# LayerNorm sums of squares from pairs added on GpSimd, and statistics one instruction later

### What does this kernel compute?

```python
def _layer_norm(x, g, b):
    mu = jnp.mean(xf, axis=-1, keepdims=True)
    var = jnp.mean(jnp.square(xf - mu), axis=-1, keepdims=True)
    y = (xf - mu) * lax.rsqrt(var + LN_EPS) * g + b
...
  h = x * (1 + scale1) + shift1
  [q | k | v | p] = h @ w_in[l]
  ...                                   # attention group and pooling group
  x = LayerNorm(alpha * x + gate1 * (concat(attn, pool) @ w_out[l]))
  h = x * (1 + scale2) + shift2
  x = LayerNorm(alpha * x + gate2 * ConvFFN(h))
```

### What does the change do?

ScalarE writes the squares of two neighbouring pieces as f32 into the halves of a buffer `y2`, GpSimd adds the halves into one bf16 tile, and TensorE sums that with one matmul instead of two, four pieces behind the projection instead of three. Pieces 22 and 23 of every `proj_ln`, and pieces 0 to 7 where `which` is 2, keep the squares in bf16 and one matmul each (`alone`). At p = 10 and 18 ScalarE now squares piece p before it takes the moments, and VectorE makes residual p before the variance. One line that adds the event name `ysqp` is left out here.

```diff
@@ -237,6 +237,12 @@
         lnq = [carve(512, F32) for _ in range(2)]
         ybf = [carve(256, BF16) for _ in range(3)]
         ysq = [carve(256, BF16) for _ in range(3)]
+        y2 = [carve(1024, F32) for _ in range(2)]
+        ysq1 = [carve(256, BF16) for _ in range(3)]
+
+        def alone(which, p):
+            return p >= NP - 2 or which == 2 and p < 8
+
 
         S = {n: Ev(nc, st, known, n) for n in EVENTS}
         x_ld = {sg: [Ev(nc, st, known, 'x_ld_%s%d' % (sg, c)) for c in range(8)] for sg in 'PS'}
@@ -398,6 +404,9 @@
                 if p >= 7:
                     e.wait_ge(S['sums'].sem, S['sums'].at((l, which, p - 6)))
                 e.tensor_tensor(out=ybf[p // 2 % 3], in0=xT[:, dc - 1, cs], in1=xT[:, dc, cs], op=ALU.add).then_inc(S['ybf'].sem, S['ybf'].did((l, which, p)))
+                if not alone(which, p):
+                    e.wait_ge(S['ysq'].sem, S['ysq'].at((l, which, p)))
+                    e.tensor_tensor(out=ysq[p // 2 % 3], in0=y2[p // 2 % 2][:, 0:512], in1=y2[p // 2 % 2][:, 512:1024], op=ALU.add).then_inc(S['ysqp'].sem, S['ysqp'].did((l, which, p)))
 
             def centre(l, which, tb):
                 e.wait_ge(S['stata'].sem, S['stata'].at((l, which, tb, 'mean')))
@@ -626,20 +635,28 @@
                         bk, spare = 6 + spare, 1 - spare
                         mod_piece(0, MOD0_AT[n], (0, 0, n), bk)
 
-            def sums(l, which, p):
+            def mean_sum(l, which, p):
                 tb, dc = p // 8, p % 8
-                s0, s1 = (0, 1) if tb % 2 == 0 else (2, 3)
                 if dc == 0:
-                    claim(('sums', l, which, tb), [s0, s1])
+                    claim(('sums', l, which, tb), [0, 1] if tb % 2 == 0 else [2, 3])
                 if dc % 2 == 1:
                     e.wait_ge(S['ybf'].sem, S['ybf'].at((l, which, p)))
-                    e.matmul(ps[:, s0, :], ones[:], ybf[p // 2 % 3][:], start=dc == 1, stop=dc == 7)
-                e.wait_ge(S['ysq'].sem, S['ysq'].at((l, which, p)))
-                e.matmul(ps[:, s1, :], ones[:], ysq[p % 3][:], start=dc == 0, stop=dc == 7).then_inc(S['sums'].sem, S['sums'].did((l, which, p)))
+                    e.matmul(ps[:, 2 * (tb % 2), :], ones[:], ybf[p // 2 % 3][:], start=dc == 1, stop=dc == 7)
+
+            def square_sum(l, which, p):
+                tb, dc = p // 8, p % 8
+                s1 = 2 * (tb % 2) + 1
+                if alone(which, p):
+                    e.wait_ge(S['ysq'].sem, S['ysq'].at((l, which, p)))
+                    e.matmul(ps[:, s1, :], ones[:], ysq1[p % 3][:], start=dc == 0, stop=dc == 7).then_inc(S['sums'].sem, S['sums'].did((l, which, p)))
+                elif dc % 2 == 1:
+                    e.wait_ge(S['ysqp'].sem, S['ysqp'].at((l, which, p)))
+                    e.matmul(ps[:, s1, :], ones[:], ysq[p // 2 % 3][:], start=dc == 1, stop=dc == 7).then_inc(S['sums'].sem, S['sums'].did((l, which, p)))
 
             def last_sums(l, which):
-                sums(l, which, NP - 2)
-                sums(l, which, NP - 1)
+                square_sum(l, which, NP - 2)
+                mean_sum(l, which, NP - 1)
+                square_sum(l, which, NP - 1)
 
             def proj_ln(l, which):
                 if which == 1:
@@ -650,7 +667,11 @@
                     tb, dc = p // 8, p % 8
                     c0, bk = tb * 512, HEAD_BANK[p % 4]
                     if p >= 3:
-                        sums(l, which, p - 3)
+                        mean_sum(l, which, p - 3)
+                        if alone(which, p - 3):
+                            square_sum(l, which, p - 3)
+                    if p >= 4 and not alone(which, p - 4):
+                        square_sum(l, which, p - 4)
                     if dc == 0 and which == 1:
                         if l == 0:
                             e.wait_ge(S['turned'].sem, S['turned'].at((l, 4 * tb + 3)))
@@ -669,7 +690,9 @@
                             rhs = mT[:, k, c0:c0 + 512]
                         ins = e.matmul(ps[:, bk, :], w[:, k, (dc % 4) * 128:(dc % 4 + 1) * 128], rhs, start=k == 0, stop=k == 7)
                     ins.then_inc(S['prod'].sem, S['prod'].did((l, which, tb, dc)))
-                sums(l, which, NP - 3)
+                mean_sum(l, which, NP - 3)
+                square_sum(l, which, NP - 3)
+                mean_sum(l, which, NP - 2)
                 for i in range(2):
                     rings.ended((('out', 'dnb')[which - 1], l, i), ('prod', (l, which, 2, 3 + 4 * i)))
                     passed[(('out', 'dnb')[which - 1], l, i)] = (l, 1, -1) if which == 1 else (l + 1, 0, -2)
@@ -849,9 +872,15 @@
             def square_in(l, which, p):
                 tb, dc = p // 8, p % 8
                 e.wait_ge(S['resid'].sem, S['resid'].at((l, which, tb, dc)))
-                if p >= 3:
-                    e.wait_ge(S['sums'].sem, S['sums'].at((l, which, p - 3)))
-                e.activation(ysq[p % 3], xT[:, dc, tb * 512:(tb + 1) * 512], AF.Square).then_inc(S['ysq'].sem, S['ysq'].did((l, which, p)))
+                if alone(which, p):
+                    dst = ysq1[p % 3]
+                    if 3 <= p < 8:
+                        e.wait_ge(S['sums'].sem, S['sums'].at((l, which, p - 3)))
+                else:
+                    dst = y2[p // 2 % 2][:, p % 2 * 512:p % 2 * 512 + 512]
+                    if p >= 4 and not alone(which, p - 4):
+                        e.wait_ge(S['ysqp'].sem, S['ysqp'].at((l, which, p // 2 * 2 - 3)))
+                e.activation(dst, xT[:, dc, tb * 512:(tb + 1) * 512], AF.Square).then_inc(S['ysq'].sem, S['ysq'].did((l, which, p)))
 
             def out(l, which, p):
 
@@ -869,11 +898,11 @@
 
             def proj_ln(l, which):
                 for p in range(NP + LAG_N):
+                    if p < NP:
+                        square_in(l, which, p)
                     if p in (10, 18):
                         moments(l, which, (p - 10) // 8)
                         rstd(l, which, (p - 10) // 8)
-                    if p < NP:
-                        square_in(l, which, p)
                     if p >= LAG_N:
                         out(l, which, p - LAG_N)
                     if p == NP:
@@ -1116,10 +1145,10 @@
 
             def proj_ln(l, which):
                 for p in range(NP + 1):
+                    if p < NP:
+                        residual(l, which, p)
                     if p in (10, 18):
                         variance(l, which, (p - 10) // 8)
-                    if p < NP:
-                        residual(l, which, p)
                     if p == 3 and which == 2 and l + 1 < DEPTH:
                         coef_next(l)
                     if p in NORM_AT:
```

More of the change, by code:

```diff
@@ L140 @@
           'border', 'pp', 'p32', 'psum', 'dT', 'pmap', 'poolT', 'kvout', 'kld', 'vld', 'sinkx', 'kzero', 'vones',
-          'score', 'expd', 'masked', 'pv', 'den', 'normd', 'turn', 'turned', 'landed0', 'landed1', 'landed2', 'landed3', 'prod', 'resid', 'ybf', 'ysq', 'sums', 'stat', 'stata', 'cent', 'centp', 'norm', 'hA', 'xaff', 'yaff',
+          'score', 'expd', 'masked', 'pv', 'den', 'normd', 'turn', 'turned', 'landed0', 'landed1', 'landed2', 'landed3', 'prod', 'resid', 'ybf', 'ysq', 'ysqp', 'sums', 'stat', 'stata', 'cent', 'centp', 'norm', 'hA', 'xaff', 'yaff',
           'up', 'ida', 'conv', 'silu', 'gated', 'down', 'dres', 'yout', 'wpld')
```

### What did one profiled run look like?

The page is one execution under the profiler, slowest core; times in us unless marked ns, Lnnn a source line. Parts: engine busy times, 40 slices in busy tenths (PEclk is TensorE's granted clock), DMA queues, the critical chain, the costliest instruction groups (busy, mean ns, idle before and its releaser), DMA issues.

```text
span 2176.6 us, 35163 instructions; the slowest of 8 cores (2167.7 to 2176.6 us)
## 1 busy us (share of the span) xinstructions
PE 2026.0 (93%) x12112; PEld 966.0 (44%) x12112; DVE 1416.7 (65%) x1723; ACT 1096.2 (50%) x1389; POOL 816.1 (37%) x741
## 2 busy tenths in 40 slices
PE   1889999999998999999999899999999899999997
PEld 0454444444444444444444444444444444444443
DVE  0475877247786787626777588743768758772677
ACT  1574744024578565304477675420447857540346
POOL 2132454114363355402454345520335435540233
PEclk9899999999999999999999999999999999999998
DMA  9891265636262045644614124464523412323303
GB/s 196 159 155 32 39 98 94 103 65 109 37 100 40 3 78 93 109 80 80 105 28 80 35 40 76 84 122 78 89 57 55 69 21 40 56 50 60 58 1 116
DMA packets 53180, 162.86 MB, mean 75 GB/s; under 512 B 25360, under 2 KB 30608, under 8 KB 38160
## 3 DMA queue, kind: packets, MB, share of 16 engines
q0 software_dynamic: 25040, 145.80, 39.1%
q1 hardware_dynamic: 27968, 14.82, 2.9%
HBM read 286.98 MB, written 8.39 MB: 136 GB/s over the span
## 4 chain that ended last, share of the span: by engine, by line
PE 72%; DVE 10%; issue 7%; ACT 6%; DMA 3%; POOL 2%; DVEq 0%; ACTq 0%; POOLq 0%
PE ps L499 41%; PE ps L689 11%; PE ps L670 10%; PE ps L563 2%; PE ps L611 2%; DMA ring<-w_q 2%; DVE xT L1087 2%; DVE U L1147 1%; ACT hT L868 1%; DVE xT L1105 1%; PE ps L582 1%; DMA ring<-w_dna 1%; DVE U L994 1%; PE ps L638 1%; PE ps L490 1%
## 5 line engine op out<-in xcount | busy, mean ns | idle before, releaser
L499 PE MATMUL ps<-hT,ring 128*128 128x512 bf16 x3168 | 700.7, 380 | 13.4 <-ACT hT L750 8.0
L904 ACT ACTIVATE U<-ps,vecs 128x1024 f32<-128x1024 f32 (+1 forms) x352 | 338.1, 988 | 713.7 <-PE ps L689 426.1
L384 POOL TENSOR_TENSOR U<-U 128x1024 bf16<-128x1024 f32 (+1 forms) x176 | 319.6, 1816 | 545.9 <-ACT U L909 545.3
L1147 DVE SCALAR_TENSOR_TENSOR U<-ps,vecs,U 128x1023 f32<-128x1023 f32 (+1 forms) x352 | 356.3, 1012 | 194.4 <-ACT U L904 194.3
L499 PEld LDWEIGHTS ps<-hT,ring 128*128 128x128 bf16 x3168 | 309.2, 98 | 389.4 <-issue 21.5
L1149 DVE SCALAR_TENSOR_TENSOR U<-ps,vecs,U 128x1023 f32<-128x1023 f32 (+1 forms) x352 | 357.5, 1016 | 37.4 <-DVE U L1147 0.9
L670 PE MATMUL ps<-U,ring 128*128 128x512 bf16 x1536 | 361.9, 380 | 1.3 <-issue 1.3
L689 PE MATMUL ps<-hT,ring 128*128 128x512 bf16 x1408 | 316.2, 379 | 6.2 <-DVE U L1149 3.5
L499 PE MATMUL ps<-U,ring 128*128 128x512 bf16 x1344 | 291.2, 379 | 1.8 <-DMA ring<-w_dna 1.8
L670 PEld LDWEIGHTS ps<-U,ring 128*128 128x128 bf16 x1536 | 150.3, 98 | 180.2 <-issue 4.1
L400 POOL TENSOR_TENSOR U<-xT 128x512 bf16<-128x512 f32 x96 | 122.1, 1273 | 255.2 <-DVE xT L1087 255.1
(11 more groups left out here) (92 smaller groups left out, 1584.1 us busy)
## 6 DMA issues: line engine op xcount, KB each, us to landing
ring<-w_mod POOLq DMA_DIRECT2D x48, 1024.0 KB, 10.4
ring<-w_up POOLq DMA_DIRECT2D x44, 1024.0 KB, 14.1
ring<-w_dna POOLq DMA_DIRECT2D x16, 896.0 KB, 9.9
ring<-w_out POOLq DMA_DIRECT2D x8, 1024.0 KB, 11.6
ring<-w_dnb POOLq DMA_DIRECT2D x8, 1024.0 KB, 10.2
y<-xT SPq DMA_DIRECT2D x24, 256.0 KB, 2.1
ring<-w_q POOLq DMA_DIRECT2D x4, 1024.0 KB, 11.0
xT<-x_in POOLq DMA_DIRECT2D x8, 512.0 KB, 36.6
```

Of the source, the lines that this page charges most:

```text
L384: e.tensor_tensor(out=mT[:, j % HALF, c0:c0 + n], in0=a_buf[:, 0:n], in1=g_buf[:, 0:n], op=ALU.mult).then_inc(S['gated'].sem, S['gated'].d ...
L499: ins = e.matmul(ps[:, 2 * s + h, :], lhs(k), rhs(k, c0 + h * 512, c0 + (h + 1) * 512), start=k == 0, stop=k == k_n - 1)
L904: e.activation(buf[:, 0:w], src, AF.Identity, bias=vecs[:, cbc + ch:cbc + ch + 1], scale=vecs[:, cwc + ch:cwc + ch + 1]).then_inc(S['ida'] ...
L1147: e.scalar_tensor_tensor(out=tv[:, :, 1:L], in0=sv[:, :, 0:L - 1], scalar=vecs[:, c_0:c_0 + 1], in1=tv[:, :, 1:L], op0=ALU.mult, op1=ALU.a ...
```

### What were the times without the change?

| | |
|---|---|
| shortest of three runs / median / longest | 2176.15 / 2288.6 / 2479.25 us |
| profiled execution / its span | 2179.07 / 2176.6 us |
| spans of the 8 cores | 2167.7 to 2176.6 us |
| TensorE matmul busy | 2026.0 us, 93%, 12,112 instructions |
| VectorE busy | 1416.7 us, 65%, 1,723 instructions |
| ScalarE busy | 1096.2 us, 50%, 1,389 instructions |
| GpSimd busy | 816.1 us, 37%, 741 instructions |
| chain that ended last | PE 72%, DVE 10%, issue 7%, ACT 6%, DMA 3%, POOL 2% |

### Faster or slower?

Run time went up by 0.65%.

The changed kernel takes 2191.27 us (median of 6 runs, 2189.72 to 2193.64), the kernel before 2177.95: the ratio is 1.0065 with a 95% interval of 1.0054 to 1.0076, about 14 us slower. (Two of the six executions of before, 2288.6 and 2479.25 us, lie over 5% above its fastest and are not in the ratio.)

What follows compares the result with a forecast made beforehand. TensorE paces each norm stage's first half; VectorE is as full in the second. From the fastest run's 2176.15 us, some 10 of 15.8 us saved survive, against 8 us of later statistics: net about 2 less, 2174 us, range 2160 to 2187.

Steps and rivals of the forecast that it cites:

- The matmuls go out as counted: Norm stages on TensorE: 72 of 192 square matmuls go, 0.22 us each, sparing about 15.8 us, the most that can be won.
- VectorE is nearly as full as TensorE: Second half of a norm stage: VectorE busy 29.14 of 32.00 us against TensorE's 31.03, so little saving expected at the end.
- The extra addition on GpSimd: Addition for pieces 20 and 21, ahead of block 1's centring: last statistics up to 1 us later per stage, 8 in eight.
- fill an idle gap of VectorE, but the moments start later: Statistics placed behind the next residual: they fill VectorE's idle gap, the moments start later; no size given.
- some 10 survive: TensorE's saving over all stages: some 10 us of the 15.8 survive.
- what is saved in the first block: First block of a norm stage: its saving moves everything earlier; no separate size given.
- TensorE wait longer for the last block's modulated output: End of a norm stage: later savings let TensorE run ahead of VectorE, then wait longer for this output; no size.
- The strongest way to a slower kernel: No saving passes VectorE and each of eight tails comes 1.3 us later: about 2187 us, within 2%; no separate chance.

### Why was the prediction wrong?

It forecast 2174 us, about 2 us less, with a range of 2160 to 2187 and 0.95 for a change within 2%. The kernel takes 2191.27 us, 14 us more: within 2%, but outside the range and on the other side.

**What held.** The matmuls go out as counted, 72 at 0.216 us, 15.5 us (the prediction took 0.22 us and 15.8). VectorE is nearly as full as TensorE in the second half of a stage before the change, 29.14 against 31.03 of 32 us, and not all of the saving showed. The extra addition on GpSimd stands ahead of its centring and of the last pair addition and puts off the last block's statistics: forecast up to 1 us a stage. Put alone into the kernel before, it made the stages 0.8 to 1.0 us longer; taken out of the changed kernel it gave 1.2 us a stage back, 8 to 9 us in all, with the ratio to before falling from 1.0065 to 1.0022 (interval 0.9992 to 1.0051). Nothing shows that GpSimd and VectorE hinder each other at the memory: VectorE's residual takes 746 ns with the 72 further GpSimd additions and 748 without, its centring 1212 and 1211. The Trainium skill (SBUF — State Buffer, Who interferes with whom) says that a VectorE instruction with at most one operand read from SBUF, outside its two-port modes, does not contend with GpSimd; these read their other tensor from PSUM, and the trace agrees.

**The step that failed.** The prediction said that statistics behind the next residual "fill an idle gap of VectorE, but the moments start later", and gave this no term in the sum. The gap is not filled. VectorE idles 1.36 us ahead of the first variance before the change and 1.37 us after it, one residual later. Before, the next residual followed that variance without a wait, as its matmuls ended meanwhile; now VectorE first waits 1.19 us for them and then again for the moments. In the new order ScalarE squares the residual that VectorE has just made and only then takes the moments, so the variance follows whichever residual precedes it by the same time, and the swap alone moves the first variance back by one piece, 2.2 us. From there on VectorE has two operations for each piece, 0.75 and 1.21 us long, and at its fastest makes a residual every 1.79 us, against 2.05 us of matmuls a piece before and 1.94 after. It makes up little: with the order alone changed, 1.0 us by the end of a stage behind attention and 0.5 us behind the gates. This is the main cause of the outcome: the new order alone, put into the kernel before, cost 9 us (ratio 1.0042, interval 1.0013 to 1.0072), and with it alone taken back the changed kernel took 2178.55 us, 1.0001 of before instead of 1.0065, 13 to 14 us less. That the order costs more with the pairs than without fits their shorter pieces, which leave VectorE less to catch up with, but this was not tried by itself.

**Where the saving went.** Of 15.8 us the prediction let some 10 survive. With the old order and pieces 20 and 21 squared singly, and the other pairs kept, the kernel is 7.5 us faster than before (ratio 0.9966, interval 0.9950 to 0.9981), 54% of the 13.8 us that 64 fewer matmuls are worth; that term was somewhat too large. One step of it also missed: what is saved in the first block does not move everything earlier. Behind attention, in the old order, the first variance comes only 0.20 us earlier than before (21.68 against 21.88 us from the start of the stage), because the block's last square sum comes one piece later and the wait for the moments grows from 1.36 to 2.03 us. Nor does TensorE wait longer for the last block's modulated output, as the prediction had it: behind the gates that wait is 0.56 us before and 0.57 us after on one core, while the wait for GpSimd's last pair addition grew from 0.62 to 1.55 us. The account closes: the kernel after is 14 us above before and that variant 7.5 us below it, 22 us apart, and the two costs measured one by one in the changed kernel are 13 to 14 and 8 to 9 us.

**The other side.** The strongest way to a slower kernel was given as 2187 us, with nothing of the saving passing VectorE and each tail 1.3 us later. The tail was sized about rightly (0.8 to 1.2 us). About half of the saving did pass, and still the kernel came out 4 us worse, because the cost of the order, 9 to 14 us, was missing.

### What carries over to other kernels?

An idle time that follows an instruction through a chain of engines (residual, square, moments, variance) is a latency and moves with that instruction; moving work ahead of it fills nothing unless the chain's start is left where it was. Before work is taken off one engine and given to another, look at the last use of that other engine in the stage: with an addition of 1.27 us in 64 places the kernel was still faster than before, and in the eight in which it stood ahead of the last statistics it cost about a microsecond each. A change of several parts is worth taking apart: here one part was worth a third of a per cent, and two others hid it.

### What did the runs show of the hardware?

TensorE's granted clock can fall behind a short wait. With the extra addition and the new order both put on the kernel before, TensorE waits 2.16 us for the last mean sum; behind it, in the third layer on one core, the granted clock was 0.57 from 1306 to 1310 us (length, busy PE, PEld, DVE, ACT, POOL, then the clock):

```profile
1303.00:1306.00 3.00, 0.84 (x5) 0.48 (x5) 1.71 (x2) 1.67 (x4) 2.05 (x2) 1.00 0.00 0
1306.00:1310.00 4.00, 4.00 (x13) 1.47 (x11) 3.41 (x4) 3.91 (x7) 2.77 (x2) 0.57 0.01 4
1310.00:1316.00 6.00, 6.00 (x30) 2.70 (x29) 4.19 (x5) 5.47 (x9) 2.96 (x3) 1.00 0.28 48
```

0.57 is for the most part the lower of the clock's two levels, 1.2 instead of 2.4 GHz. The same 58 matmuls of the next stage take 14.37 us there:

```profile
1305.20 0.38 PE L639 MATMUL ps<-U,ones 128*128 128x512 bf16 x1 [2.16 <-POOL U L401]
1305.41 0.38 PE L641 MATMUL ps<-U,ones 128*128 128x512 bf16 x1
1305.63 14.37 PE L692 MATMUL ps<-hT,ring 128*128 128x512 bf16 x58
```

and 12.68 us in the second layer, behind a wait of the same length, where the clock stayed at 1.00:

```profile
765.16 0.38 PE L639 MATMUL ps<-U,ones 128*128 128x512 bf16 x1 [2.16 <-POOL U L401]
765.37 0.38 PE L641 MATMUL ps<-U,ones 128*128 128x512 bf16 x1
765.59 12.68 PE L692 MATMUL ps<-hT,ring 128*128 128x512 bf16 x58
```

Behind the wait of 1.44 us in the same place of the changed kernel the matmuls took 12.68 us again. Over all cores, and all stages but the last, this trace has 48 waits of 2.10 to 2.18 us in this place, and behind 28 of them the granted clock fell to 0.50 within 1.5 us. In the seven other traces these waits are 1.6 us or shorter, and it fell behind none of the 392; 56 of these are from the changed kernel with both costs undone, traced in the same series of runs. The length alone does not decide: in the attention of the kernel before, the clock was 0.50 from 1219 to 1221 us behind a wait of 1.38 us between small matmuls. What decides was not tried. A longer tail thus costs its own length and, at times, 1.7 us of TensorE's pace besides. Of these 0.6 us reached the next stage's first latent matmul, 14.20 us behind the start of the 58 instead of 13.58, as it otherwise waits 0.91 us there.
